# Pair 0's tokens turned on TensorE, and new orders at both ends of a hybrid-layer kernel

## The chip, the cores and the metric

The kernel runs on all 8 cores of one Trainium2 chip. Each core computes 512 of the 4096 tokens of the output; no data pass between cores. The time is that of the slowest core in device microseconds (us).

## The reference

One layer: a normalised projection feeds a gated linear attention (GLA, 4 heads) and a short gated convolution; their output projection is added, then a sigmoid gate times a per-layer embedding, then a last normalisation.

```python
n = rmsnorm(x)
q, k, v, g_gla, a_low, cb, cc, cu, g_conv = split(n @ w_in)
log_a = log_sigmoid(a_low @ w_alpha_up + b_alpha) / 16
# state: S_t = diag(a_t) S_{t-1} + k_t v_t^T, read at the end of each chunk of 64
y_gla = rmsnorm(q . S_end) * silu(g_gla)
y_conv = cb * conv3(cc * cu) * silu(g_conv)
h = x + concat(y_gla, y_conv) @ w_out
h = h + sigmoid(h @ w_ple_gate + b_ple_gate) * (p @ w_ple)
out = rmsnorm(h)
```

## The kernel before

Every product is made to nearly fp32 precision with three products of a cheaper type: a value is split into a high part (a copy rounded to that type, names ending in H) and a low part (the rest, ending in L), and `three` multiplies high by high, high by low and low by high.

**The early part** brings the state up to the core's own tokens. The 3584 tokens ahead are taken in 14 pairs of 2 x 128 tokens, backwards in time; `t` is one half of a pair. Of pair c the kernel needs the tokens twice: turned (`xt_raw`, split into `XTH` and `XTL`), as the stationary side of `keys(c, t)`, and plain (`x_raw`, split into `XH` and `XL`), for the sums of squares and for `outer(p, t, fs)`, the product of decayed keys and tokens that is summed over all pairs (`f` is one of two row halves). Between them lie, for each pair: `keys_out` on ScalarE (`k_sb`, `a_rep`, scaled by the root from `x_square` and `x_norm`), `turn_a` on TensorE (a_rep turned), `a_high` and `a_low` (`aT`), `logits` on TensorE, `logit_parts` on VectorE, `log_sigmoid` on ScalarE, `scans` on VectorE, `decay` on ScalarE (`decT`), `turn_decay` on TensorE, and `decayed_keys` and `split_keys` on VectorE. `KAH` and `KAL` are the split weights of keys and decay, `ka_raw` their source, scaled by `vec`; `wup` is the second decay weight.

All orders are written out by hand, one list for each engine, with semaphores between; each list runs strictly in its order. Those of pairs 0 to 2 are written singly, from pair 3 on a loop runs. `first_keys` handles pair 0 in four quarters of the depth (L530 to L540). DMAs go out on two queues: ScalarE issues the four quarters of `ka_raw` ahead of its first work, SP all others in its list's order. ScalarE copies the high parts of pair 0 and pair 1, VectorE takes the low parts. Idle products of `mean_d` run on TensorE at the start.

**The middle part** (values, states, gates, convolution, output projection) is not touched. **The closing part** makes the gate: 5 tiles `gate0` to `gate4` on all 512 columns, then tiles 5 to 7 on columns 0 to 287 (a) and on 288 to 511 (b). For each, ScalarE takes a sigmoid, VectorE multiplies and adds (`mix`), ScalarE squares (`out_sq`) and scales (`final_scale`), VectorE sums squares (`acc`). TensorE makes the mean of squares (`out_mean`), ScalarE its inverse root as a logarithm and an exponential (`out_root`), VectorE the last products (`scale_out`), SP stores. Sigmoid and logarithm live in two tables of ScalarE, so a table load stands between them.

## Time and profile before

| What | Value |
|---|---|
| median of 3 runs | 494.61 us (492.5 to 509.7) |
| the profiled execution | 494.53 us, span 492.6 us on core 7 |
| spans of the cores | 487.5 to 492.6 us |
| TensorE busy | 473.1 us, 96% of the span |
| VectorE, ScalarE, GpSimd busy | 256.6, 263.5, 146.1 us |

The span runs from the first to the last instruction of the slowest core; the time holds about 2 us more. PE is TensorE, DVE VectorE, ACT ScalarE, SP the engine that issues most DMAs. A share of busy time is an average over parts with different limits, so the parts are read singly.

### The profile page before, as it was taken

Reading aid. Unit: us, or ns where it says so; the run is one execution under the profiler, and the core shown is the slowest. Engines: PE = TensorE matmul, PEld = TensorE weight load, DVE = VectorE, ACT = ScalarE, POOL = GpSimd, SP = SyncE. Lnnn points to the kernel's source line nnn. Section 1 sums busy time; section 2 is a strip of 40 time slices with the busy share of each in tenths; the row PEclk is TensorE's granted clock in tenths of the full one; section 3 lists DMA queues with packets and bytes.
Section 4 is the critical chain, followed back from the end, with each engine's and each line's share of the span. In section 5 each row is a group of like instructions: output and inputs, shape, how many; then the busy total and the mean of one; then the engine's idle time right before and its main releaser. Section 6 shows DMA issues by size and latency. Waiting matters only on the chain.

```text
span 492.6 us, 7159 instructions; the slowest of 8 cores (487.5 to 492.6 us)
## 1 busy us (share of the span) xinstructions
PE 473.1 (96%) x2806; PEld 417.8 (85%) x2806; DVE 256.6 (52%) x375; ACT 263.5 (53%) x463; POOL 146.1 (30%) x81
## 2 busy tenths in 40 slices
PE   8597999999999999999999999999999999999994
PEld 8495888999999998788898798989898888888894
DVE  3467798898999986634405204054613111105645
ACT  3558688887777764756103322382742232455365
POOL 1000000002111111894000333528394577733300
PEclk9788999999999999999999999999999999999998
DMA  7977366765564206210001227422222332333004
GB/s 215 302 276 252 112 239 248 258 214 213 215 214 171 86 1 249 97 44 2 1 1 44 85 86 221 164 87 86 85 87 85 100 115 86 85 107 107 2 0 172
DMA packets 15714, 64.24 MB, mean 130 GB/s; under 512 B 1632, under 2 KB 3904, under 8 KB 11712
## 3 DMA queue, kind: packets, MB, share of 16 engines
q1 hardware_dynamic: 15104, 62.65, 37.6%
q10 hardware_dynamic: 576, 1.11, 0.8%
q8 instruction: 23, 0.38, 0.3%
q14 instruction: 11, 0.09, 0.1%
HBM read 61.67 MB, written 2.10 MB: 129 GB/s over the span
## 4 chain that ended last, share of the span: by engine, by line
PE 75%; DVE 10%; ACT 6%; DMA 4%; issue 3%; SPq 2%; POOL 1%; DVEq 0%; ACTq 0%
PE bank L504 23%; PE bank L505 23%; PE bank L506 23%; DMA x_raw<-x_pre_dram 3%; DVE sig L1230 3%; DVE res L1230 1%; DVE XL L1230 1%; DVE XTL L1230 1%; ACT sig L1186 1%; PE bank L572 1%; ACT out_sq L1194 1%; DVE cum L1310 1%; DMA w_raw<-w_tiles_dram 1%; ACT WH L852 1%; PE bank L552 1%
## 5 line engine op out<-in xcount | busy, mean ns | idle before, releaser
L447 POOL TENSOR_TENSOR WL<-w_raw,WH 128x1024 fp32r<-128x1024 f32 x40 | 98.5, 2471 | 224.7 <-ACT WH L852 224.6
L504 PE MATMUL bank<-NH,WH 128*128 128x512 f32 (+2 forms) x240 | 80.7, 336 | 1.1 <-POOL NL L447 1.1
L505 PE MATMUL bank<-NL,WH 128*128 128x512 f32 (+2 forms) x240 | 80.3, 334 | 0.0
L506 PE MATMUL bank<-NH,WL 128*128 128x512 f32 (+2 forms) x240 | 80.1, 334 | 0.0
L504 PE MATMUL bank<-KAH,XTH 128*128 128x272 f32 x224 | 67.3, 301 | 7.0 <-DVE XTL L1230 4.2
L506 PE MATMUL bank<-KAH,XTL 128*128 128x272 f32 x224 | 66.5, 297 | 0.0
L505 PE MATMUL bank<-KAL,XTH 128*128 128x272 f32 x224 | 66.5, 297 | 0.0
L852 ACT ACTIVATE WH<-w_raw 128x1024 fp32r<-128x1024 f32 x40 | 41.8, 1057 | 30.7 <-DMA w_raw<-w_tiles_dram 30.6
L504 PEld LDWEIGHTS bank<-KAH,XTH 128*128 128x128 f32 x224 | 44.1, 197 | 8.6 <-DVE XTL L1230 4.4
L504 PEld LDWEIGHTS bank<-NH,WH 128*128 128x128 f32 x240 | 45.2, 188 | 6.6 <-POOL NL L447 1.3
L506 PEld LDWEIGHTS bank<-NH,WL 128*128 128x128 f32 x240 | 45.2, 188 | 4.9
L505 PEld LDWEIGHTS bank<-NL,WH 128*128 128x128 f32 x240 | 45.3, 189 | 4.7
L504 PE MATMUL bank<-XH,KDH 128*128 128x512 f32 x112 | 47.0, 420 | 0.9 <-DVE XL L1230 0.9
L505 PE MATMUL bank<-XL,KDH 128*128 128x512 f32 x112 | 44.7, 399 | 0.0
L505 PEld LDWEIGHTS bank<-KAL,XTH 128*128 128x128 f32 x224 | 44.2, 197 | 0.4
L506 PE MATMUL bank<-XH,KDL 128*128 128x512 f32 x112 | 44.5, 398 | 0.0
L506 PEld LDWEIGHTS bank<-KAH,XTL 128*128 128x128 f32 x224 | 44.0, 197 | 0.0
L1230 DVE TENSOR_TENSOR XTL<-xt_raw,XTH 128x1024 fp32r<-128x1024 f32 (+1 forms) x30 | 34.2, 1142 | 12.9 <-ACT XTH L852 12.7
L1230 DVE TENSOR_TENSOR XL<-x_raw,XH 128x1024 fp32r<-128x1024 f32 x28 | 38.4, 1377 | 0.1
L447 POOL TENSOR_TENSOR NL<-xo,NH 128x514 fp32r<-128x514 f32 x8 | 11.8, 1480 | 75.4 <-ACT NH L852 75.4
L865 ACT ACTIVATE squares<-x_raw 128x1024 bf16<-128x1024 f32 x28 | 29.5, 1053 | 0.5
L504 PE MATMUL bank<-HH,WH 128*128 128x512 f32 (+2 forms) x88 | 29.6, 336 | 0.0
(172 smaller groups left out, 967.9 us busy)
## 6 DMA issues: line engine op xcount, KB each, us to landing
w_raw<-w_tiles_dram SPq DMA_DIRECT2D x40, 512.0 KB, 3.5
x_raw<-x_pre_dram SPq DMA_DIRECT2D x13, 1024.0 KB, 5.0
xt_raw<-xt_pre_dram SPq DMA_DIRECT2D x12, 1024.0 KB, 5.4
xo<-x_own_dram SPq DMA_DIRECT2D x2, 1028.0 KB, 8.5
own_tok<-x_tok_dram SPq DMA_DIRECT2D x2, 1024.0 KB, 8.6
wv_raw<-w_v_dram SPq DMA_DIRECT2D x1, 2048.0 KB, 11.6
res<-x_own_dram SPq DMA_DIRECT2D x1, 2048.0 KB, 12.4
ka_raw<-w_ka_dram ACTq DMA_DIRECT2D x4, 272.0 KB, 7.1
```

Of the source, the lines that this page charges most:

```text
L447: pool.tensor_tensor(out_ap, raw_ap, hi_ap.bitcast(F32), ALU.subtract).then_inc(done, 1)
L504: nc.tensor.matmul(out_ap, hi, rhs_hi, start=start, stop=False)
L505: nc.tensor.matmul(out_ap, hi, rhs_lo, start=False, stop=False)
L506: return nc.tensor.matmul(out_ap, lo, rhs_hi, start=False, stop=stop)
L552: mm = nc.tensor.transpose(bank[0:UP, t * P:t * P + P], a_rep[:, t], ident[:])
L572: mm = nc.tensor.transpose(bank[:, at:at + P], decT[:, f, t * P:t * P + P], ident[:])
L852: return nc.scalar.activation(out_ap, in_ap, ACT.Copy, **kw)
L865: nc.scalar.activation(squares[:], x_raw[p % 4][:, t], ACT.Square, accum_out=ssq[:, t:t + 1]).then_inc(x_sq, 1)
L1186: last_read(nc.scalar.activation(sig[m % 2][:, cols], bank[:, 0:cols.stop - cols.start], ACT.Sigmoid, bias=vec[:, V_BG + m:V_BG + m + 1]), ...
L1194: nc.scalar.activation(out_sq[m % 2][:, cols], res[:, m, cols], ACT.Square).then_inc(h2_sq, 1)
L1230: return nc.vector.tensor_tensor(out_ap, a, b, op)
L1310: nc.vector.tensor_tensor_scan(here[:, f, 1:PAIR + 1], z_min[:, f], loga[:, f], start, ALU.add, ALU.subtract).then_inc(scanned, 1)
```

## The change

Pair 0 is no longer loaded turned. Its plain tokens are laid out on the host in four blocks of 256 columns and loaded as four quarters (`x_raw_first`); TensorE turns each quarter with four transposes into one bank (`turn_first`), ScalarE takes the high part out of that bank, VectorE the low part. SP issues these quarters in turn with those of `ka_raw`, behind `vec` and the identity; ScalarE issues none. VectorE makes the high part of pair 1. The lists of TensorE, ScalarE and VectorE for pairs 0 to 2 are in a new order. In the closing part the first root's table load moves ahead of the square of tile 5b, VectorE takes the squares of tiles 6b and 7b, and the last scalings of ScalarE stand behind its last root. Cut to its core:

```diff
-WARM_UP = 12
-FIRST_IDLE, SHORT_IDLE = 8, 4
-END_IDLE = 8
+WARM_UP, SHORT_IDLE = 20, 4
+END_IDLE = 4
...
             sp.dma_start(vec[:], vectors).then_inc(vec_loaded, 16)
-
+            sp.dma_start(ident[:], eye).then_inc(eye_loaded, 16)
+            first_tokens = x_pre[0].rearrange("p t c -> p (t c)").rearrange("p (i t c) -> p i t c", i=4, t=2)
             for i in range(4):
                 k = slice(2 * i, 2 * i + 2)
-                sp.dma_start(xt_raw[0][:, k], xt_pre[0, :, k]).then_inc(xt_first[i], 16)
+                sp.dma_start(x_raw_first[:, i], first_tokens[:, i]).then_inc(x_first[i], 16)
+                sp.dma_start(ka_raw[:, k], w_ka[:, k]).then_inc(ka_first[i], 16)
             for half in range(2):
                 k = slice(4 * half, 4 * half + 4)
                 sp.dma_start(xt_raw[1][:, k], xt_pre[1, :, k]).then_inc(xt_second[half], 16)
-            sp.dma_start(ident[:], eye).then_inc(eye_loaded, 16)
             sp.dma_start(up_raw[:], w_up).then_inc(up_loaded, 16)
-            for t in range(2):
-                sp.dma_start(x_raw[0][:, t], x_pre[0, :, t]).then_inc(x_first[t], 16)
             load_xt(2)
             load_x(1)
...
+            def turn_first(i):
+                name = f"xT{i}"
+                bank = fill(name)
+                pe.wait_ge(x_first[i], 16)
+                for k in range(2):
+                    for t in range(2):
+                        at = k * PAIR + t * P
+                        mm = nc.tensor.transpose(bank[:, at:at + P], x_raw_first[:, i, t, k * P:k * P + P], ident[:])
+                done(mm, name)
+
+            def first_keys(i):
+
+                wait_read(pe, f"xT{i}")
+                for k in range(2 * i, 2 * i + 2):
...
                 for m in (KT - 2, KT - 1):
-                    if (m, half) == (KT - 2, 1):
+                    if (m, half) == (KT - 1, 1):
                         pe.wait_ge(out_rstd, 1)
                         idle(ps[USES["fstat0"][0]], END_IDLE)
                     pe.wait_ge(h2_sq, step_count(m, half))
...
             pe.wait_ge(memsets, 2)
-            idle(ps[3], WARM_UP)
+            idle(ps[7], WARM_UP)
             pe.wait_ge(memsets, 3)
-            idle(ps[3], FIRST_IDLE)
-            pe.wait_ge(first_hi, 1)
-            idle(ps[3], SHORT_IDLE)
-            first_keys()
-            keys(1, 0)
-            keys(1, 1, (0,))
+            pe.wait_ge(eye_loaded, 16)
+            turn_first(0)
+            idle(ps[7], SHORT_IDLE)
+            for i in range(4):
+                if i < 3:
+                    turn_first(i + 1)
+                first_keys(i)
+            keys(1, 0, (0,))
             turn_a(0)
-            keys(1, 1, (1,))
+            keys(1, 0, (1,))
             logits(0)
+            keys(1, 1)
             keys(2, 0)
-            keys(2, 1)
             turn_decay(0)
+            keys(2, 1, (0,))
             turn_a(1)
-            outer(0, 0, (0,))
+            keys(2, 1, (1,))
             logits(1)
-            outer(0, 1, (0,))
-            keys(3, 0)
+            outer(0, 0, (0, 1))
+            outer(0, 1, (0, 1)).then_inc(m_used, 1)
+            turn_decay(1)
+            keys(3, 0, (0,))
             turn_a(2)
-            turn_decay(1)
-            outer(0, 0, (1,))
+            keys(3, 0, (1,))
             logits(2)
-            outer(0, 1, (1,)).then_inc(m_used, 1)
             keys(3, 1)
-            outer(1, 0, (0, 1))
+            outer(1, 0, (0,))
             turn_decay(2)
             for p in range(FIRST_FULL, NPRE):
-                if p > FIRST_FULL:
-                    outer(p - LAG, 0, (0,))
-                else:
-                    outer(p - LAG, 1, (0,))
+                outer(p - LAG, 0, (0,) if p > FIRST_FULL else (1,))
                 turn_a(p)
                 if p > FIRST_FULL:
                     outer(p - LAG, 0, (1,))
-                    outer(p - LAG, 1, (0,))
-                    logits(p)
-                    outer(p - LAG, 1, (1,)).then_inc(m_used, 1)
-                else:
-                    outer(p - LAG, 1, (1,)).then_inc(m_used, 1)
-                    logits(p)
+                outer(p - LAG, 1, (0,))
+                logits(p)
+                outer(p - LAG, 1, (1,)).then_inc(m_used, 1)
...
-            for i in range(4):
-                k = slice(2 * i, 2 * i + 2)
-                act.dma_start(ka_raw[:, k], w_ka[:, k]).then_inc(ka_first[i], 16)
             nc.scalar.preload_act_table_set(LOG_EXP)
             act.wait_ge(vec_loaded, 16)
             for k in range(KT):
-                if k % 2 == 0:
-                    first_high(k // 2)
                 act.wait_ge(ka_first[k // 2], 16)
                 copy(KAH[:, k], ka_raw[:, k], scale=vec[:, V_NORM + k:V_NORM + k + 1]).then_inc(ka_hi, 1)
-            act.wait_ge(up_loaded, 16)
-            copy(wup[:], up_raw[:]).then_inc(up_hi, 1)
-            second_high(0)
-            second_high(1)
+                if k % 2 == 1:
+                    first_high(k // 2)
             act.wait_ge(memsets, 1)
             x_square(0, 0)
             x_square(0, 1)
             x_norm(0)
             keys_out(0, 0)
             keys_out(0, 1)
+            act.wait_ge(up_loaded, 16)
+            copy(wup[:], up_raw[:]).then_inc(up_hi, 1)
             a_high(0)
             x_high(0, 0)
             x_high(0, 1)
+            xt_high(2)
             log_sigmoid(0)
             x_square(1, 0)
             decay(0)
@@ -1065,17 +1076,17 @@
             log_sigmoid(1)
             x_norm(2)
             keys_out(2, 0)
+            decay(1)
             keys_out(2, 1)
-            decay(1)
             a_high(2)
             x_high(1, 0)
             x_square(3, 0)
             xt_high(4)
             log_sigmoid(2)
+            x_high(1, 1)
+            decay(2)
             x_square(3, 1)
-            x_high(1, 1)
             x_norm(3)
-            decay(2)
             keys_out(3, 0)
...
             for m, half, cols, name in gate_steps():
                 gate_sigmoid(m, half, cols, name)
-                if (m, half) == (KT - 2, 1):
-
-                    continue
-                if (m, half) == (KT - 1, 1):
-                    nc.scalar.preload_act_table_set(LOG_EXP)
-                    square_out(KT - 2, half, cols)
-                square_out(m, half, cols)
-                if (m, half) == (KT - 1, 1):
-                    final_scale(KT - 2, half, cols)
-                final_scale(m, half, cols)
-                if W_GATE + 5 + m < N_W:
-                    w_high(W_GATE + 5 + m)
                 if (m, half) == (WHOLE_GATES, 1):
                     nc.scalar.preload_act_table_set(LOG_EXP)
                     out_root(0)
-            out_root(1)
+                elif (m, half) == (WHOLE_GATES + 1, 1):
+                    square_out(WHOLE_GATES, half, cols)
+                    final_scale(WHOLE_GATES, half, cols)
+                elif (m, half) == (KT - 1, 1):
+                    nc.scalar.preload_act_table_set(LOG_EXP)
+                    out_root(1)
+                    final_scale(KT - 2, half, cols)
+                    final_scale(KT - 1, half, cols)
+                else:
+                    square_out(m, half, cols)
+                    final_scale(m, half, cols)
+                if W_GATE + 5 + m < N_W:
+                    w_high(W_GATE + 5 + m)
...
             dve.wait_ge(vec_loaded, 16)
             for k in range(KT):
-                if k % 2 == 0:
-                    first_split(k // 2)
                 dve.wait_ge(ka_hi, k + 1)
                 stt(KAL[:, k], ka_raw[:, k], vec[:, V_NORM + k:V_NORM + k + 1], KAH[:, k].bitcast(F32), ALU.mult,
                     ALU.subtract).then_inc(ka_lo, 1)
-
-            xt_low(1, 0)
-            xt_low(1, 1)
+                if k % 2 == 1:
+                    first_split(k // 2)
+
+            for half in range(2):
+                xt_high(1, half)
+                xt_low(1, half)
             dve.wait_ge(up_hi, 1)
             tt(wup[32:64], up_raw[32:64], wup[32:64].bitcast(F32), ALU.subtract).then_inc(up_lo, 1)
+            a_low(0)
             xt_high(2, 0)
             xt_low(2, 0)
-            a_low(0)
-            xt_high(2, 1)
+            logit_parts(0)
             xt_low(2, 1)
-            logit_parts(0)
+            scans(0)
             make_halo_diag()
             x_low(0, 0)
-            scans(0)
-            xt_high(3, 0)
             decayed_keys(0)
             split_keys(0)
             a_low(1)
             x_low(0, 1)
             logit_parts(1)
+            xt_high(3, 0)
             xt_low(3, 0)
             scans(1)
             xt_low(3, 1)
+            decayed_keys(1)
+            split_keys(1)
             a_low(2)
             xt_high(4, 0)
-            decayed_keys(1)
-            split_keys(1)
             logit_parts(2)
             x_low(1, 0)
+            scans(2)
             xt_low(4, 0)
-            scans(2)
             xt_low(4, 1)
             x_low(1, 1)
...
+            def last_square(m, cols):
+
+                dve.wait_ge(h2_made, step_count(m, 1))
+                dve.wait_ge(acc_made, sum_count(min(m - 2, KT - 3), 1))
+                tt(out_sq[m % 2][:, cols], res[:, m, cols], res[:, m, cols], ALU.mult).then_inc(h2_sq, 1)
...
                 mix(m, half, cols, name)
-                if m < KT - 2:
-                    sum_squares(m, half, cols)
                 if (m, half) == (WHOLE_GATES, 1):
                     scale_out(0, 0)
                     scale_out(0, 1)
+                elif (m, half) == (WHOLE_GATES + 1, 1):
+                    sum_squares(WHOLE_GATES, half, cols)
+                    last_square(m, cols)
+                elif (m, half) == (KT - 1, 1):
+                    last_square(m, cols)
+                elif m < KT - 2:
+                    sum_squares(m, half, cols)
             for half, i in ((0, 2), (1, 0), (1, 1), (1, 2)):
                 scale_out(half, i)
```

ScalarE behind the last KA slices, before: in names a number tells copies of a tile apart, so XTH_55 is pair 0's high part, XTH_56 pair 1's, xt_raw_49 to 51 and XTL_52 to 54 are the three buffers of turned tokens.

```order
L852 ACTIVATE XTH_55<-xt_raw_49 128x512
L852 ACTIVATE KAH<-ka_raw,vec 128x272 x2
L852 ACTIVATE wup<-up_raw 96x256
L852 ACTIVATE XTH_56<-xt_raw_50 128x1024 x2
L865 ACTIVATE squares,ssq<-x_raw_57 128x1024 x2
L871 ACTIVATE ln_x<-ssq,eps 128x2
L879 ACTIVATE rstd<-ln_x 128x2
L880 ACTIVATE rvar<-ln_x 128x2
L852 ACTIVATE k_sb<-bank,rvar 128x256
L852 ACTIVATE a_rep<-bank,rstd 128x3x16
```

After:

```order
L864 ACTIVATE KAH<-ka_raw,vec 128x272 x2
L864 ACTIVATE XTH_55<-bank 128x512
L880 ACTIVATE squares,ssq<-x_raw_first 128x1024 x2
L886 ACTIVATE ln_x<-ssq,eps 128x2
L894 ACTIVATE rstd<-ln_x 128x2
L895 ACTIVATE rvar<-ln_x 128x2
L864 ACTIVATE k_sb<-bank,rvar 128x256
L864 ACTIVATE a_rep<-bank,rstd 128x3x16
L864 ACTIVATE k_sb<-bank,rvar 128x256
L864 ACTIVATE a_rep<-bank,rstd 128x3x16
L864 ACTIVATE wup<-up_raw 96x256
L864 ACTIVATE aT<-bank 96x256
```

The copies of wup and of pair 1 are gone from ahead of the squares.

VectorE from pair 0's last quarter to the first logits, before:

```order
L1230 TENSOR_TENSOR XTL_52<-xt_raw_49,XTH_55 128x512
L1233 SCALAR_TENSOR_TENSOR KAL<-ka_raw,vec,KAH 128x272 x2
L1230 TENSOR_TENSOR XTL_53<-xt_raw_50,XTH_56 128x1024 x2
L1230 TENSOR_TENSOR wup<-up_raw,wup 32x256
L1247 CAST XTH_55<-xt_raw_51 128x1024
L1230 TENSOR_TENSOR XTL_54<-xt_raw_51,XTH_55 128x1024
L1230 TENSOR_TENSOR aT<-bank,aT 32x256
L1247 CAST XTH_55<-xt_raw_51 128x1024
L1230 TENSOR_TENSOR XTL_54<-xt_raw_51,XTH_55 128x1024
L1291 TENSOR_SCALAR z_min<-bank 128x512
L1233 SCALAR_TENSOR_TENSOR loga<-z_min,bank 128x512
```

After:

```order
L1244 SCALAR_TENSOR_TENSOR KAL<-ka_raw,vec,KAH 128x272 x2
L1241 TENSOR_TENSOR XTL_52<-bank,XTH_55 128x512
L1258 CAST XTH_56<-xt_raw_50 128x1024
L1241 TENSOR_TENSOR XTL_53<-xt_raw_50,XTH_56 128x1024
L1258 CAST XTH_56<-xt_raw_50 128x1024
L1241 TENSOR_TENSOR XTL_53<-xt_raw_50,XTH_56 128x1024
L1241 TENSOR_TENSOR wup<-up_raw,wup 32x256
L1241 TENSOR_TENSOR aT<-bank,aT 32x256
L1258 CAST XTH_55<-xt_raw_51 128x1024
L1241 TENSOR_TENSOR XTL_54<-xt_raw_51,XTH_55 128x1024
L1307 TENSOR_SCALAR z_min<-bank 128x512
L1244 SCALAR_TENSOR_TENSOR loga<-z_min,bank 128x512
```

Pair 1's casts come in, one cast of pair 2 goes out, and aT's low part and the logits (z_min, loga) pass parts of pair 2.

ScalarE from the first root's table load to the end, before:

```order
L1223 ACT_TABLE_LOAD
L1204 ACTIVATE r_out<-bank,eps 128x288
L1206 ACTIVATE r_out<-r_out 128x288
L1186 ACT_TABLE_LOAD
L1186 ACTIVATE sig_129<-bank,vec 128x224
L1186 ACTIVATE sig_130<-bank,vec 128x224
L1214 ACT_TABLE_LOAD
L1194 ACTIVATE out_sq_131<-res 128x224
L1194 ACTIVATE out_sq_132<-res 128x224
L852 ACTIVATE res<-res,vec 128x224 x2
L1204 ACTIVATE r_out<-bank,eps 128x224
L1206 ACTIVATE r_out<-r_out 128x224
```

After:

```order
L1222 ACT_TABLE_LOAD
L1215 ACTIVATE r_out<-bank,eps 128x288
L1217 ACTIVATE r_out<-r_out 128x288
L1197 ACT_TABLE_LOAD
L1197 ACTIVATE sig_132<-bank,vec 128x224
L1205 ACTIVATE out_sq_135<-res 128x224
L864 ACTIVATE res<-res,vec 128x224
L1197 ACTIVATE sig_133<-bank,vec 128x224
L1228 ACT_TABLE_LOAD
L1215 ACTIVATE r_out<-bank,eps 128x224
L1217 ACTIVATE r_out<-r_out 128x224
L864 ACTIVATE res<-res,vec 128x224 x2
```

The load stands ahead of the square of 5b, the squares of the last two tiles are gone, and two scalings end the list.

## Rows read from the trace of the kernel before

**Rows 1.** The list of cores: span, and mean granted TensorE clock.
```profile
core 5: 487.5 us, clock 0.995
...
core 7: 492.6 us, clock 0.983
```

**Rows 2.** What TensorE waited for: us in total, times, longest.
```profile
PE bank L504 <- DVE XTL L1230: 4.2, 3, 3.0
PE bank L504 <- DVE KAL L1233: 2.7, 1, 2.7
PE bank L552 <- ACT a_rep L852: 2.1, 2, 1.9
...
PE bank L504 <- DVE XL L1230: 0.9, 1, 0.9
```

**Rows 3.** Windows: length; busy us of PE, PEld, DVE, ACT, POOL; clock; DMA share; GB/s.
```profile
20.00:32.00 12.00, 8.99 (x51) 8.78 (x51) 5.33 (x7) 7.51 (x16) 0.00 (x0) 0.72 0.86 303
40.00:48.00 8.00, 6.52 (x24) 4.89 (x25) 6.22 (x10) 7.07 (x18) 0.00 (x0) 0.79 0.80 273
80.00:190.00 110.00, 110.00 (x711) 100.41 (x710) 97.10 (x129) 85.75 (x174) 11.67 (x7) 1.00 0.46 166
```

**Rows 4.** SP's queue: start, us that one issue took; two issues taken singly.
```profile
2.59 1.61 SPq L393 DMA_DIRECT2D xt_raw<-xt_pre_dram  x1
...
10.27 0.71 SPq L400 DMA_DIRECT2D x_raw<-x_pre_dram  x1
```

**Rows 5.** The same two transfers, list of DMA issues: KB, us from issue to landing.
```profile
xt_raw<-xt_pre_dram SPq DMA_DIRECT2D x1, 256.0 KB, 12.6
...
x_raw<-x_pre_dram SPq DMA_DIRECT2D x1, 512.0 KB, 13.9
```

**Rows 6.** ScalarE in order of time: start, us, line, operation [idle before].
```profile
15.24 0.63 ACT L852 ACTIVATE XTH<-xt_raw 128x512 fp32r<-128x512 f32 x1 [0.18 <-DMA xt_raw<-xt_pre_dram]
15.78 0.92 ACT L852 ACTIVATE KAH<-ka_raw,vec 128x272 fp32r<-128x272 f32 x2
...
22.93 1.06 ACT L865 ACTIVATE squares<-x_raw 128x1024 bf16<-128x1024 f32 x1
...
27.00 0.31 ACT L852 ACTIVATE a_rep<-bank,rstd 128x48 f32<-128x48 f32 x1
```

**Rows 7.** VectorE in order of time, where pair 2 is split.
```profile
26.81 0.69 DVE L1247 CAST XTH<-xt_raw 128x1024 fp32r<-128x1024 f32 x1 [2.05 <-DMA xt_raw<-xt_pre_dram]
27.54 1.23 DVE L1230 TENSOR_TENSOR XTL<-xt_raw,XTH 128x1024 fp32r<-128x1024 f32 x1
```

**Rows 8.** TensorE in order of time: the first of pair 1's key products.
```profile
23.24 0.60 PE L504 MATMUL bank<-KAH,XTH 128*128 128x272 f32 x1 [3.01 <-DVE XTL L1230]
```

**Rows 9.** The chain that ended last, near 70 us: start, us, what.
```profile
67.26 0.70 DVE z_min L1291
...
71.59 0.64 ACT decT L965
...
72.37 0.63 PE bank L572 x4
...
73.23 0.23 PE bank L505
...
79.58 0.12 PE bank L504
```

**Rows 10.** ScalarE in the closing part, in order of time.
```profile
479.30 1.28 ACT L1223 ACT_TABLE_LOAD   x1
...
483.69 1.28 ACT L1214 ACT_TABLE_LOAD   x1
484.99 0.67 ACT L1194 ACTIVATE out_sq<-res 128x224 f32<-128x224 f32 x2
...
486.49 0.45 ACT L1204 ACTIVATE r_out<-bank,eps 128x224 f32<-128x224 f32 x1
```

**Rows 11.** VectorE's last three products, in order of time.
```profile
487.40 2.16 DVE L1230 TENSOR_TENSOR res<-res,r_out 128x448 f32<-128x448 f32 x3 [1.51 <-ACT r_out L1206]
```

More of the change, by code:

```diff
@@ L97, in psum_uses @@
 def psum_uses():
-    order = [(f"k{c}{t}", 2 * (c - 1) + t) for c in (1, 2) for t in range(2)] + [(f"M{f}{half}", 2 * f + half) for f in range(2) for half in range(2)]
+    order = [(f"xT{i}", i) for i in range(4)] + [(f"k1{t}", 2 + t) for t in range(2)] + [(f"M{f}{half}", 2 * f + half) for f in range(2) for half in range(2)]
     for c in range(NCHAIN):
@@ L102, in psum_uses @@
             order += [("q0", 4), ("q1", 5)]
-        order += [(f"k{c}{t}", 4 + t) for t in range(2) if c not in (1, 2)] + [(f"aT{c}", 6), (f"z{c}", 6)]
+        order += [(f"k{c}{t}", 4 + t) for t in range(2) if c != 1] + [(f"aT{c}", 6), (f"z{c}", 6)]
         if c == STAT_PERIOD:
@@ L585, in outer @@
                     for half in range(2):
+                        if p == 0:
+                            i = slice(2 * half, 2 * half + 2)
+                            mm = three(ps[2 * f + half][:].rearrange("p (i c) -> p i c", i=2), KDH[0][:, t, rows],
+                                       KDL[0][:, t, rows], XH_first[:, i, t], XL_first[:, i, t], first, last)
+                            continue
                         cols = slice(half * 512, half * 512 + 512)
@@ L864, in x_square @@
                     act.wait_ge(x_ln, p)
-                nc.scalar.activation(squares[:], x_raw[p % 4][:, t], ACT.Square, accum_out=ssq[:, t:t + 1]).then_inc(x_sq, 1)
+                tokens, spare = x_raw[p % 4][:, t], squares[:]
+                if p == 0:
+                    for i in range(4):
+                        act.wait_ge(x_first[i], 16)
+                    tokens, spare = x_raw_first[:, :, t], spare.rearrange("p (i c) -> p i c", i=4)
+                nc.scalar.activation(spare, tokens, ACT.Square, accum_out=ssq[:, t:t + 1]).then_inc(x_sq, 1)
             def x_norm(p):
```

40 lines of the change are left out of this document (22 added, 18 removed).

## The prediction

> **What bounds the kernel now.** I read the list of cores first. The slowest core, 7, spans 492.6 us and core 5 only 487.5 [rows 1]; all run the same program, so 5 us lie in what differs between cores. Next I read the windows of core 7: from 80 to 190 us TensorE is busy for 110.00 of 110.00 us [rows 3]. There nothing but less TensorE work helps, and the change takes none away. What can be won lies before 80 us and after the last product.
>
> The list of what TensorE waits for shows the early part [rows 2]. In the whole run it waits 4.2 us for XTL, 2.7 for KAL, 2.1 for a_rep and 0.9 for XL, nearly all in the first 75 us. The longest wait ends at 23.24 us, when pair 1's keys begin after 3.01 us idle [rows 8]; so the keys of pair 0 ended at 20.2. The granted clock is the second loss: 0.72 of full speed from 20 to 32 us and 0.79 from 40 to 48 [rows 3], so (0.28 x 12) + (0.21 x 8) = 5.1 us are lost there to the lower of the two levels (1.2 instead of 2.4 GHz). About 0.4 of it falls into the wait before 23.24, so I count 4.7. These stretches begin where TensorE has stood idle for 2 to 3 us shortly before. The DMA engines are 0.86 busy from 20 to 32 us at 303 GB/s: the early part lives on what has landed.
>
> The sum is made on the profiled execution, 494.53 us, of which 492.6 are span; the median of the runs shown is 494.61.
>
> **What the change does at the start.** It removes pair 0's turned tokens (1024 KB) from the stream; the plain tokens take their place ahead of pair 1's. TensorE turns them: 16 turns. Four turns of the same shape take 0.63 us [rows 9], so 2.5 us in all, or 5 at the lower clock. They stand where TensorE now waits for KAL for 2.7 us and before the first keys, so I cost them at nothing; without that cover they cost 2.5 to 5.
>
> When does pair 0's data arrive? In the order of bytes, what must land now up to the last quarter of xt_raw is 20 + 1024 + 1088 KB (vec, xt_raw, ka_raw), and it lands at 2.59 + 12.6 = 15.2 us [rows 4, 5]. After the change it is 20 + 64 + 1024 + 1088 KB, 64 KB more, thus about 15.4; call it A. The weights ka_raw now come through SP's queue too, alternating with the tokens. SP's issues took 0.71 to 1.61 us each here [rows 4]; at 0.71 the last of the eight begins at 1.5 + 7 x 0.71 = 6.5 us, long before its bytes can move. I take the low end, since SP's queue alone fed the engines at 303 GB/s from 20 us on [rows 3]; the other end is a rival below.
>
> From A on, ScalarE scales the last two KA slices (0.92) and copies the last turned quarter (0.63) [rows 6], and VectorE subtracts (0.7, a little over half of the 1.23 for twice the columns [rows 7]): the last 12 key products, 0.125 us each [rows 9], start at A + 2.2 and end at A + 3.7 = 19.1 instead of 20.2. **Gain 1.1.** VectorE then makes pair 1's first half itself, a cast of 0.69 and a subtraction of 1.23 [rows 7], so those keys start at A + 4.1 = 19.5 instead of 23.24. Queued behind these on VectorE stand only wup's and aT's low parts, wanted later.
>
> ScalarE squares pair 0's tokens right after its last turned quarter. From the first square to the second a_rep it takes 22.93 to 27.31, 4.4 us [rows 6], so turn_a(0) is ready at A + 1.5 + 4.4 = A + 5.9; TensorE gets there at A + 4.1 + 1.5 = A + 5.6.
>
> **What waits remain.** Two chains decide. From logits to the finished decay takes 67.26 to 72.23, 5.0 us [rows 9]. From ScalarE's second square to the second a_rep takes the same 4.4 less the first square, 1.06 and 0.2 for its sum: 3.1 us [rows 6]. I set against each what TensorE now does meanwhile (24 key products of 0.12 to 0.13 for each t of a pair, so 3.0 us, and 1.5 for a half of them; 6 outer products of 0.23 for each t and f, so 1.4 us [rows 9]):
> - before pair 1's keys 0.4, at turn_a(0) 0.3 (above);
> - turn_decay(0): 6.0 us of keys cover 5.0; no wait;
> - turn_a(1): 0.6 + 1.5 us against 3.1, since the second square follows the decay on ScalarE: 0.9;
> - turn_decay(1): the whole outer product of pair 0, 5.5, covers 5.0;
> - turn_decay(2): 3.0 + 1.4 against 5.0: 0.6;
> - turn_a(3): 0.6 + 1.4 against 3.1: 1.1.
> Pair 2's turned tokens take the place, in bytes, of the second half of the plain tokens now: 4340 KB ahead and with it, both times. They land at 10.27 + 13.9 = 24.2 [rows 4, 5] instead of 26.8, where VectorE waits for them now [rows 7]. VectorE needs them by about A + 7.1 = 22.5, so what follows is up to 1.7 late; I take 1.5 on this core. Sum of waits: 0.4 + 0.3 + 0.9 + 0.6 + 1.1 + 1.5 = 4.8, against 7.2 now (XTL 4.2, a_rep 2.1, XL 0.9).
>
> For the clock I leave one stretch as from 40 to 48 us: 1.7 lost against 4.7. No wait of over 1.5 us should be left behind pair 0, but pair 0 itself still starts and stops with its quarters.
>
> **Gain at the start:** 1.1 + (7.2 - 4.8) + (4.7 - 1.7) = 6.5 us. Bounds: 3.5, if 3.0 us of waits return; 11.2, if 4.7 more vanish.
>
> Moved at no cost: the copy of wup passes behind pair 0's key outputs, beside the first half of pair 1's keys; without that cover it costs the 0.4 that it takes. Half of pair 2's cast moves to ScalarE, about 1.0 us ahead of log_sigmoid, beside 6 us of keys; if these are late, it costs 1.0. The trace of before has no subtraction of this size that reads a bank; between no difference and twice its 0.7 I take none, as the row of 1.23 is nearest, and only the last of four would show.
>
> **The closing part.** Now the table load for the first root begins at 479.30, behind the square and the scaling of gate 5b, and with a load for the next sigmoids behind that root; the last load begins at 483.69, after the sigmoids of 6b and 7b; the squares follow at 484.99 (0.67), and 0.83 later the last root begins, 486.49 [rows 10]. VectorE's last three products start at 487.40 and take 2.16 [rows 11]. The count of loads stays at three. After the change the first load starts right behind gate 5b's sigmoid, about 1.8 earlier, near 477.5; with two loads of 1.28 and a root of 0.9 (486.49 to 487.40) the sigmoid of 6b runs near 481.0; that of 7b then ends when its bank allows, 483.4 to 483.7. VectorE multiplies, adds and squares (0.4 each: 224 columns at the 1.2 ns that its last 1792 columns take [rows 11], and 0.1), to 484.6 or 484.9, while the last load runs beside it (1.28, to 484.7 to 485.0). With the same 0.83 the last root begins at 485.4 to 485.75 instead of 486.49. **Gain 0.7 to 1.1; I take 1.0.** The scaling of tiles 6 and 7 moves behind the root, about as long as the two squares (0.67); of VectorE's last three products only the third reads them, and the first two take 1.3 of the 2.16. So it is hidden, and costs 0.7 if it isn't. The idle products ahead of the last mean fall from 8 to 4; they end before VectorE's last square in both.
>
> The last load ends at 484.97 and the square starts at 484.99 [rows 10]: a switch costs 1.28 and nothing more here. The Trainium skill's page "ScalarE: Activation LUTs" (What ACT_TABLE_LOAD costs) says that each switch costs a drain as well, 2.66 us together. By that the last switch would end at 486.1 to 486.4 and the closing gain shrink to 0.1 to 0.4, an estimate of 487.8 in all. The rows decide for the short price.
>
> **Sum:** 494.5 - 6.5 - 1.0 = 487.0 us.
>
> **Rivals.**
> - *Better:* the remaining waits of 3.0 that are not DMA (0.4, 0.3, 0.9, 0.6, 1.1, less overlap) and the low-clock stretch vanish as well: 487.0 - 3.0 - 1.7 = 482.3. Core 5 speaks for it: clock 0.995 and 5.1 us less already [rows 1]. Against it: the 3.1 us chain on ScalarE has no cover at two places. Chance 0.24.
> - *ScalarE and VectorE become the bound:* from 80 to 190 us VectorE is busy 97.10 of 110 us [rows 3]. If the early part, squeezed by 6 us, has no slack, old waits return, a_rep's 2.1 and XL's 0.9: 490.0. Chance 0.23.
> - *The change doesn't do what it says:* the quarters land so late that pair 1's keys start as now; only the end gains: 493.5. It has 64 KB more ahead of pair 0's last quarter, which speaks for it; pair 1's shorter path after landing speaks against. Chance 0.06.
> - *Slower, one queue:* if every issue of the eight quarters on SP takes 1.61 us [rows 4], the last begins at 1.5 + 7 x 1.61 = 12.8, and with the same 12.6 to landing arrives at 25.4 instead of 15.4: 487.0 + 10.0 = 497.0. It decides against the change once A passes 15.4 + 7.5 = 22.9. For it: the fourth issue did take 1.61. Against: a later one, of twice the size, took 0.71 [rows 4]. Chance 0.03.
>
> **The numbers.** The forecast holds 0.44, with its own range 484.5 to 489. About 2% (9.9 us, so 484.7) is what a measurement of this kernel can tell from no change. Faster by more: 0.24 and 0.04 of the forecast's low end, 0.28. Slower: 0.03. Within: 0.69. The range 481.8 to 491.0 takes in the forecast, the busy engines and three quarters of the better case, and leaves out 0.06 + 0.03 + 0.06 and some tails.
>
> **What would show it.** On the slowest core after: pair 0's last key product near 19 and pair 1's first near 19.5; TensorE's waits before 75 us at 4 to 5 us behind pair 0, the longest at turn_a; one low-clock stretch behind 20 us; the first table load of the closing part directly behind gate 5b's sigmoid, and 0.8 us from VectorE's last square to the last root. Wrong it would be if the last quarter of ka_raw lands after 19, if ScalarE or VectorE is busy without a break from 20 to 45 us while TensorE waits, or if the last load ends after the last square.

## The result and the profile after

The kernel after takes 486.26 us in the median of its four runs (485.43 to 486.5), the kernel before 493.56 in the median of all four of its own; the ratio is 0.986, with a 95% interval of 0.9843 to 0.9877. That is 6.9 us less (6.1 to 7.7), a change of under 2%. Comparisons, the ratio among them, leave out executions in which the cores of one die ran at a visibly lower clock: one of the kernel before here (509.7 us), and three of five in the experiment without the turns.

| What | Before | After |
|---|---|---|
| the profiled execution | 494.53 us, span 492.6 (core 7) | 486.05 us, span 484.3 (core 0) |
| spans of the eight cores | 487.5 to 492.6 us | 481.1 to 484.3 us |
| TensorE busy from 20 to 48 us, mean of the cores | 22.97 of 28 us | 26.47 of 28 us |
| lost there to the lower clock, mean of the cores | 2.24 us | 0 |
| pair 1's first key product, mean of the cores | 21.39 us | 19.56 us |
| first product on the core's own tokens, mean | 196.59 us | 190.45 us |
| last large product to VectorE's last multiplication, median of the cores | 7.08 us | 5.84 us |

The own tokens' first product is a good landmark: in every kernel here TensorE waits there 1.05 us for GpSimd's NL, and between 80 us and this place it never waits. The head of the kernel gives 6.1 us up to there in the mean of the cores (7.9 between the two slowest), the end 1.2.

Windows of TensorE, first the kernel before on core 7, then the kernel after on core 0, the slowest of each: length; busy us (count); clock; DMA share; GB/s.

```profile
20.00:48.00 28.00, 22.73 (x130) 0.82 0.83 287
```

```profile
20.00:48.00 28.00, 26.65 (x187) 1.00 0.90 314
```

The windows of core 0 after, with all engines as in [rows 3]:

```profile
13.40:16.70 3.30, 3.30 (x17) 3.30 (x16) 1.71 (x4) 0.97 (x4) 0.00 (x0) 0.50 0.85 250
20.00:32.00 12.00, 11.82 (x93) 11.47 (x92) 11.27 (x17) 10.14 (x22) 0.00 (x0) 1.00 0.89 316
40.00:48.00 8.00, 7.33 (x51) 6.56 (x51) 7.00 (x12) 5.10 (x14) 0.00 (x0) 1.00 0.97 346
80.00:190.00 110.00, 110.00 (x691) 99.53 (x690) 95.94 (x126) 82.13 (x165) 12.00 (x8) 1.00 0.50 177
```

Core 0 has one stretch at half clock, in pair 0. Behind 20 us no core has one before the last few microseconds. From 20 to 32 us VectorE now works 11.27 of 12 us, where core 7 before had 5.33, the least of all cores; the means of the cores are 10.63 after and 8.55 before.

TensorE's waits on core 0 in order of time, against [rows 2, 8]:

```profile
22.00 0.36 PE L505 MATMUL bank<-KAH,XTH 128*128 128x272 f32 x1 [0.18 <-DVE XTL L1241]
...
34.17 0.29 PE L562 MATMUL bank<-ident,a_rep 128*96 128x128 f32 x1 [0.32 <-ACT a_rep L864]
34.64 0.31 PE L562 MATMUL bank<-ident,a_rep 128*96 128x128 f32 x1 [0.18 <-ACT a_rep L864]
...
42.99 0.63 PE L582 MATMUL bank<-ident,decT 128*128 128x128 f32 x4 [0.67 <-ACT decT L980]
...
52.31 0.63 PE L582 MATMUL bank<-ident,decT 128*128 128x128 f32 x4 [0.79 <-ACT decT L980]
...
54.79 0.29 PE L562 MATMUL bank<-ident,a_rep 128*96 128x128 f32 x1 [0.47 <-ACT a_rep L864]
55.26 0.32 PE L562 MATMUL bank<-ident,a_rep 128*96 128x128 f32 x1 [0.18 <-ACT a_rep L864]
```

With one of 0.14 for aT, at 57.12, they make 2.9 us behind pair 0. How pair 0 ends shows the chain that ended last, core 0 (start, us, what):

```profile
2.13 8.50 DMA ka_raw<-w_ka_dram
10.72 0.53 ACT KAH L864
...
12.92 0.40 PE bank L505
...
15.70 0.85 PE bank L538 x4
...
18.20 0.45 PE bank L538 x4
18.67 0.61 ACT XTH L864
19.30 0.69 DVE XTL L1241
19.99 0.61 DVE XTH L1258
20.63 1.24 DVE XTL L1241
21.86 0.14 issue
22.00 0.36 PE bank L505
```

On core 0 the chain does not hang on the last quarter's landing but on the first's: from 12.92 TensorE runs without a wait, and the turn of the last quarter, whose tokens landed at 15.1, stands at 18.04 behind the products of the earlier quarters. ScalarE, VectorE and pair 1's split follow that turn. On core 4 it does hang on the last landing: that quarter of ka_raw is there at 15.63, and ScalarE, then TensorE behind VectorE, wait for it.

```profile
15.65 0.93 ACT L864 ACTIVATE KAH<-ka_raw,vec 128x272 fp32r<-128x272 f32 x2 [2.18 <-DMA ka_raw<-w_ka_dram]
```

```profile
17.84 0.39 PE L505 MATMUL bank<-KAH,XTH 128*128 128x272 f32 x1 [1.82 <-DVE XTL L1241]
```

The closing part, ScalarE on core 0, against [rows 10]:

```profile
469.67 0.43 ACT L1197 ACTIVATE sig<-bank,vec 128x224 f32<-128x224 f32 x1
470.11 1.28 ACT L1222 ACT_TABLE_LOAD   x1
471.41 0.50 ACT L1215 ACTIVATE r_out<-bank,eps 128x288 f32<-128x288 f32 x1
...
472.40 1.28 ACT L1197 ACT_TABLE_LOAD   x1
473.70 0.45 ACT L1197 ACTIVATE sig<-bank,vec 128x224 f32<-128x224 f32 x1
...
475.85 1.28 ACT L1228 ACT_TABLE_LOAD   x1
477.85 0.45 ACT L1215 ACTIVATE r_out<-bank,eps 128x224 f32<-128x224 f32 x1 [0.72 <-PE bank L748]
```

The last large product starts at 475.07 and the last root at 477.85, 2.78 us later; before it was 482.46 and 486.49, 4.03.

### The profile page after: what moved, and what is told of

Its sections match the earlier page's. It is cut to its first block, busy times and chain, and to the rows that moved or that the text cites. A ratio compares the mean times of both kernels' runs of the same rounds, so it can differ in the third digit from the quotient of the medians.

```text
span 484.3 us, 7177 instructions; the slowest of 8 cores (481.1 to 484.3 us)
## 1 busy us (share of the span) xinstructions
PE 470.1 (97%) x2814; PEld 415.4 (86%) x2814; DVE 257.0 (53%) x378; ACT 261.0 (54%) x460; POOL 145.3 (30%) x81
## 4 chain that ended last, share of the span: by engine, by line
PE 78%; DVE 8%; ACT 6%; DMA 3%; issue 3%; POOL 1%; SPq 0%; DVEq 0%; ACTq 0%
PE bank L505 24%; PE bank L506 24%; PE bank L507 24%; DVE sig L1241 2%; DMA ka_raw<-w_ka_dram 2%; DVE XTL L1241 2%; DMA w_raw<-w_tiles_dram 1%; PE bank L582 1%; DVE res L1241 1%; ACT sig L1197 1%; ACT out_sq L1205 1%; ACT WH L864 1%; DVE cum L1326 1%; PE bank L705 1%; PE bank L562 1%
## 5 line engine op out<-in xcount | busy, mean ns | idle before, releaser
L507 PE MATMUL bank<-KAH,XTL 128*128 128x272 f32 x224 | 65.2, 291 | 0.0
L505 PEld LDWEIGHTS bank<-KAH,XTH 128*128 128x128 f32 x224 | 42.8, 191 | 2.2 <-DVE XTL L1241 1.2
L506 PEld LDWEIGHTS bank<-KAL,XTH 128*128 128x128 f32 x224 | 42.7, 191 | 0.4
L505 PE MATMUL bank<-XH,KDH 128*128 128x512 f32 x104 | 42.9, 412 | 0.0
L507 PEld LDWEIGHTS bank<-KAH,XTL 128*128 128x128 f32 x224 | 42.7, 191 | 0.0
L506 PE MATMUL bank<-XL,KDH 128*128 128x512 f32 x104 | 41.0, 394 | 0.0
L507 PE MATMUL bank<-XH,KDL 128*128 128x512 f32 x104 | 40.9, 394 | 0.0
L1241 DVE TENSOR_TENSOR XL<-x_raw,XH 128x1024 fp32r<-128x1024 f32 x26 | 36.0, 1389 | 0.1
L1241 DVE TENSOR_TENSOR XTL<-xt_raw,XTH 128x1024 fp32r<-128x1024 f32 x26 | 31.4, 1212 | 0.1
L506 PE MATMUL bank<-HL,WH 128*128 128x512 f32 (+2 forms) x88 | 29.4, 334 | 0.0
## 6 DMA issues: line engine op xcount, KB each, us to landing
wv_raw<-w_v_dram SPq DMA_DIRECT2D x1, 2048.0 KB, 13.4
res<-x_own_dram SPq DMA_DIRECT2D x1, 2048.0 KB, 14.8
```

Source lines behind the costliest of these rows:

```text
L505: nc.tensor.matmul(out_ap, hi, rhs_hi, start=start, stop=False)
L506: nc.tensor.matmul(out_ap, hi, rhs_lo, start=False, stop=False)
L507: return nc.tensor.matmul(out_ap, lo, rhs_hi, start=False, stop=stop)
L1241: return nc.vector.tensor_tensor(out_ap, a, b, op)
```

## The experiments

Times are against the kernel before, measured beside it. The landmarks are means over the eight cores of each profiled execution: pair 1's first key product, the own tokens' first product, and the clock lost from 20 to 48 us (28 times one minus the window's clock).

| Kernel | ratio (95%) | pair 1 | own | clock lost |
|---|---|---|---|---|
| before | 1 | 21.39 | 196.59 | 2.24 |
| after | 0.986 (0.9843 to 0.9877) | 19.56 | 190.45 | 0 |
| closing part alone | 0.9962 (0.9948 to 0.9977) | 21.06 | 196.10 | 1.72 |
| early part alone | 0.9881 (0.9863 to 0.99) | 20.11 | 190.87 | 0 |
| turns alone | 1.0039 (1.0022 to 1.0057) | 22.02 | 198.11 | 3.57 |
| late copy of wup alone | 0.9994 (0.998 to 1.0009) | 19.56 | 195.91 | 0.91 |
| turns and late copy | 0.9995 (0.9979 to 1.0012) | 20.12 | 196.72 | 1.79 |
| after without turns | two runs, 489.74 and 490.08 us | 20.11 | 194.30 | 1.68 |
| before, 20 and 14 idle products | 1.0041 (1.0026 to 1.0056) | 24.27 | 198.90 | 0.07 |
| before, 11 and 7 idle products | 0.9987 (0.9976 to 0.9997) | 21.43 | 195.97 | 0 |
| after, first quarter's parts first | 0.9847 (0.9832 to 0.9861) | 19.57 | 190.49 | 0 |
| after, two queues | 0.9873 (0.9848 to 0.9898) | 20.68 | 190.78 | 0 |
| after, orders moved | 0.9841 (0.9821 to 0.9862) | 19.30 | 189.53 | 0 |
| all of it and VectorE's order | 0.9819 (0.9795 to 0.9843) | 19.70 | 189.43 | 0.21 |

The closing part alone has the early part of before, and the early part alone that of after. Their landmarks still differ, by 0.33 and 0.55 us at pair 1 and by 0.49 and 0.42 at the own tokens, so a difference of half a microsecond between two rows says nothing.

**The two ends apart.** The closing part of the change in the kernel before (the orders of roots, squares and table loads, the last two squares on VectorE, END_IDLE 4), and the kernel after with the closing part of before.

> The kernel before with the closing part of the change alone (the order of roots, squares and table loads, the last two squares on VectorE, END_IDLE 4). Theory: what the closing part gives is the shorter way from the last product to VectorE's last multiplication, 7.1 us in the traces of the kernel before on all eight cores and 5.8 in those of the kernel after, and it is there without the rest: about 1.2 us less than the kernel before, ratio 0.9975, first table load directly behind gate 5b's sigmoid. Rival (each switch of tables costs a drain beside its load): 0.1 to 0.4 us less, ratio 0.999.

> The kernel after with the closing part of before: all that is changed lies before 80 us. Theory: 6 to 8 us less than the kernel before (the eight cores reach the same place at 188 to 192 us instead of 194.6 to 200.2, 6.1 us earlier in the mean and 7.9 on the slowest), ratio 0.984 to 0.988, and with the closing part's 1.2 that makes the whole. Rival (the two parts are not independent, the closing part gains more once the cores are nearer to each other): under 5 us less, ratio over 0.990.

The closing part is worth 1.9 us by the ratio (1.1 to 2.6); in the trace the way from the last product to VectorE's last multiplication is 5.84 us on all cores, as after, so 1.24 of it is shown there. The early part is worth 5.9 (4.9 to 6.8), just short of the 6 to 8 expected. Together 7.8, with the whole at 6.9: they add up within their intervals.

**The turns alone.** Everything of before but pair 0's loads, turns and banks:

```diff
-                sp.dma_start(xt_raw[0][:, k], xt_pre[0, :, k]).then_inc(xt_first[i], 16)
+                sp.dma_start(x_raw_first[:, i], first_tokens[:, i]).then_inc(x_first[i], 16)
+                sp.dma_start(ka_raw[:, k], w_ka[:, k]).then_inc(ka_first[i], 16)
...
-            first_keys()
+            for i in range(4):
+                if i < 3:
+                    turn_first(i + 1)
+                first_keys(i)
             keys(1, 0)
```

> The kernel before with pair 0's plain tokens turned by TensorE, the new loads, and its banks, and with everything else of before: the orders of pairs 1 to 3, ScalarE casting both halves of pair 1, the closing part. Theory (the orders carry the gain): ScalarE reaches pair 1's casts only behind the last turned quarter and the copy of wup, whose bytes now land behind pair 1's, so pair 1's keys wait 2 us or more again, turn_a(1) waits 1.9 as before, a low-clock stretch follows near 37 to 42 us: between 1 us slower and 2 us faster than before. Rival (the shorter stream of bytes carries the gain, as the prediction's first step had it): pair 1's keys begin near 19.5 us and 4 us or more are gained.

It is 1.9 us slower, more than the 1 us allowed for, and the rival falls: the new stream of bytes alone gains nothing. ScalarE, core 0 of this kernel, has pair 0's last quarter at 17.52 and then stands still:

```profile
17.52 0.57 ACT L870 ACTIVATE XTH<-bank 128x512 fp32r<-128x512 f32 x1
20.38 0.42 ACT L870 ACTIVATE wup<-up_raw 96x256 fp32r<-96x256 f32 x1 [2.29 <-DMA up_raw<-w_up_dram]
20.70 1.99 ACT L870 ACTIVATE XTH<-xt_raw 128x1024 fp32r<-128x1024 f32 x2
```

The kernel before has the same wait, 3.86 us on core 7: ScalarE waits for the 96 KB of up_raw, queued behind pair 1's tokens, and only then casts those tokens.

```profile
20.56 0.42 ACT L852 ACTIVATE wup<-up_raw 96x256 fp32r<-96x256 f32 x1 [3.86 <-DMA up_raw<-w_up_dram]
20.89 1.99 ACT L852 ACTIVATE XTH<-xt_raw 128x1024 fp32r<-128x1024 f32 x2
```

**The copy of wup, alone and with the turns.**

```diff
-            act.wait_ge(up_loaded, 16)
-            copy(wup[:], up_raw[:]).then_inc(up_hi, 1)
             second_high(0)
             second_high(1)
+            act.wait_ge(up_loaded, 16)
+            copy(wup[:], up_raw[:]).then_inc(up_hi, 1)
```

> The kernel before with one thing moved: ScalarE's copy of wup stands behind its two casts of pair 1 instead of ahead of them. In the trace of the kernel before ScalarE waits 2.5 us (core 0) and 3.9 (core 7) for up_raw to land and only then casts pair 1, whose bytes are there 1 to 3 us sooner. Theory (that wait, not pair 0's bytes, held pair 1's keys): they begin at 20.2 to 20.6 us on cores 0 and 7 instead of 22.64 and 23.24, the low-clock stretches near 21 to 29 us go away, turn_a(1) still waits 1.9: 2 to 4 us less than before, ratio 0.992 to 0.996. Rival (the wait only moves to pair 0's squares, whose tokens land at 22 to 24 us): turn_a(0) waits as much more as the keys won, and the time is the same.

> The run with pair 0's turns alone again, with ScalarE's copy of wup behind pair 0's key outputs as in the kernel after; the orders of pairs 1 to 3 are still those of before. Theory (two late things hold the start one behind the other, wup's bytes ahead of pair 1's casts and pair 0's tokens ahead of its squares; the turns take away the one, the moved copy the other, and only both together win): pair 1's keys begin near 19.5 to 20 us and turn_a(0) does not wait; turn_a(1) still waits 1.9 us with a low-clock stretch after it. Half of what the early part gave, 2 to 4 us less than the kernel before, ratio 0.992 to 0.996. Rival (the orders behind pair 0 carry it all): 0 to 1 us less, ratio over 0.998.

Pair 1's keys begin at 19.56 us in the mean, as early as in the kernel after, and the time does not change: the rival holds, though the wait shows at logits(0) as well as at turn_a(0). What was won is waited away at the next places. On core 4 of the first of the two, ScalarE's squares now wait for pair 0's tokens, and TensorE for logits(0) and, as before, turn_a(1):

```profile
21.80 1.06 ACT L865 ACTIVATE squares<-x_raw 128x1024 bf16<-128x1024 f32 x1 [2.34 <-DMA x_raw<-x_pre_dram]
```

```profile
PE bank L552 <- ACT a_rep L852: 2.6, 4, 1.9
PE bank L504 <- DVE XTL L1230: 1.9, 2, 1.0
PE bank L504 <- DVE XL L1230: 1.5, 2, 0.9
PE bank L561 <- DVE aT L1230: 1.4, 1, 1.4
```

With the turns the squares no longer wait, yet turn_a(1) still does (2.1 us in all), XTL and XL too, and the time is the kernel before's again. The theory that these two together give half is refuted.

**The orders without the turns.** The kernel after with pair 0's loads of before; first_keys() as before.

> The kernel after without its turns: pair 0's turned tokens are loaded again, its plain ones behind pair 1's, ka_raw from ScalarE's queue, as before; the orders of all three engines for pairs 1 to 3, the late copy of wup and the closing part are those of the kernel after. Theory (the orders carry what was won between 20 and 60 us, and they need pair 0's plain tokens early): pair 1's keys begin near 19.5 to 20.5 us without the turns, but pair 0's squares start when the tokens land, at 20 to 23 us, and turn_a(0), which TensorE now reaches 1.5 us into pair 1's keys, waits 2.5 to 5 us for a_rep; the later waits are as short as in the kernel after: 2.5 to 4 us more than the kernel after, 489 to 490.5 us, ratio to the kernel before 0.991 to 0.995. Rival (the orders carry all, the turns nothing): within 1 us of the kernel after, ratio 0.986 to 0.988. Second rival (the orders are worth nothing without the turns): only the closing part's 1.2 to 1.9 us are left, ratio 0.996 to 0.998.

The two runs, 489.74 and 490.08 us, lie 3 us under their kernel before (492.58 to 493.29) and 3.7 over the kernel after. TensorE on core 5 and its window:

```profile
24.77 0.92 PE L552 MATMUL bank<-ident,a_rep 128*96 128x128 f32 x2 [3.50 <-ACT a_rep L846]
```

```profile
20.00:32.00 12.00, 8.45 (x45) 7.97 (x44) 6.88 (x11) 9.28 (x19) 0.00 (x0) 0.72 0.88 305
```

So the theory holds: turn_a(0) waits 3.50 us here (2.4 to 5.0 on the eight cores), and on seven of them a low-clock stretch goes with it. At the landmark the orders with the late copy give 2.3 us, the turns with the late copy none, all three 6.1. The orders need the early tokens, and the tokens need the orders. What the late copy adds once both are there was not tested.

**The clock by itself.** Idle products in the kernel before, where TensorE waits; no data comes sooner. First with 20 and 14, then:

```diff
             first_keys()
+            idle(ps[7], 11)
             keys(1, 0)
...
             turn_decay(0)
+            idle(ps[4], 7)
             turn_a(1)
```

> The kernel before with TensorE kept busy at its two longest waits: 20 idle products (0.13 us each, 2.6 us) ahead of pair 1's keys, 14 (1.8 us) ahead of turn_a(1); no data comes earlier. Theory (the low clock follows TensorE's waits): the stretches at half clock that begin at 21 to 29 us (cores 2 and 7) and at 37 to 46 us (seven of eight cores) go away, 1.7 us for each; the cores that waited 3 us gain 1.7 to 5, the others gain 1.7 and lose up to 2.6 at the first place, where they waited less: 1.5 to 3.5 us less in all, ratio 0.993 to 0.997. Rival (the clock follows something else, such as the DMA load): the stretches stay and the time is the same or longer.

> The run before with idle products again, with half as many, since 20 took 4.5 us there, 0.22 each: 11 (2.4 us) ahead of pair 1's keys and 7 (1.6 us) ahead of turn_a(1). Theory (the low clock follows TensorE's waits and is part of what the change gave back): no low-clock stretch behind 20 us, as in that run, and 0 to 2 us less than the kernel before, ratio 0.996 to 1.000, against 1.004 there. Rival (the clock plays no part in the time): the same 1.004, or no change that follows the number of idle products.

In both the window from 20 to 48 us is at 0.99 to 1.00 of full speed (2.4 GHz) on every core, on core 7 of the second for example, which was at 0.82 before:

```profile
20.00:48.00 28.00, 24.84 (x180) 1.00 0.84 278
```

So the lower clock there does follow TensorE's waits of 1.9 to 3 us, though not every one: before, core 5 waited 1.89 at turn_a(1) like the others and kept the full clock. With the stretches gone the second kernel's time falls by 0.6 us (0.1 to 1.2), against 2.24 lost by the rows; its landmark, 0.6 sooner, hardly moves more than two executions differ. The 0.6 is net, as the 2.4 us of idle products ahead of pair 1's keys also stand on the five cores that waited 1.6 us or less there. A part is waited away behind it: on core 7 TensorE then waits 0.56 for XL and twice 0.95 for XTL, from 40.7 to 46.0 us, 2.5 together, where it had 1.2 between 46 and 50 us. The first attempt made the kernel 2.0 us slower instead of faster, because I took the count of a row for products; its 20 idle products, expected at 2.6 us, show as

```profile
19.21 4.62 PE L740 MATMUL bank<-mean_d 128*128 128x128 f32 x40
```

two records each, 0.22 us a product from start to start.

**Pair 0 and the queues.** In the kernel after, ScalarE's first_high(0) and VectorE's first_split(0) ahead of the first KAH and KAL; and, apart from it, ka_raw's four issues moved from SP's queue to ScalarE's.

> The kernel after with ScalarE and VectorE making the first turned quarter's two parts ahead of the first KAH and KAL. Theory (pair 0 is bound by TensorE from its first product on, not by its last quarter: 48 products and three turns take 7.1 us behind the first product on cores 0 to 2, 5 and 6, without a wait): the first product comes up to 1.0 us sooner where ka_raw's first quarter lands behind x_raw_first's, the last of pair 0 as much sooner: 0.5 to 1.0 us less than the kernel after, ratio to the kernel before 0.984. Rival (the last quarter's landing sets the end, as the prediction had it): no change, 0.986.

> The kernel after with ka_raw's four quarters issued from ScalarE's queue again. Theory (what lands when follows from the bytes ahead of it and not from the number of queues): the last quarters land where they land in the kernel after, 13 to 16 us, and the time stays, ratio to the kernel before 0.986. Rival (SP's issues are dear): SP's eight issues begin 2 us or more sooner, the first quarters land sooner and up to 2 us are gained, ratio 0.982.

In the first, pair 0's last key product starts 0.64 us sooner in the mean (18.45 against 19.09), and pair 1's first does not move. The order did not give all of the 0.64, as in this execution the last quarter of ka_raw landed 0.41 us sooner too (14.51 against 14.92 in the mean). Theory and rival are both half right: the last product starts at the later of two moments, 7.05 us behind the first product, with two turns between (not three), and 3.7 us behind that landing. In this kernel, the kernel after and the early part alone that is so to 0.3 us on 22 of 24 cores; the other two had a half-clock stretch in pair 0. On four cores VectorE now waits for pair 1's tokens, core 1 the longest:

```profile
19.01 0.69 DVE L1259 CAST XTH<-xt_raw 128x1024 fp32r<-128x1024 f32 x1 [1.58 <-DMA xt_raw<-xt_pre_dram]
```

The time, 0.9847, can't be told from the kernel after's. With two queues the landings move, against the expectation: the last quarter of the weights comes sooner (10.7 to 12.9 us instead of 13.4 to 16.3), the first tokens later (7.7 to 11.2 instead of 5.5 to 8.9). The time again can't be told from the kernel after's, so neither a cost of one queue nor a gain shows. The Trainium skill's page "DMA: Bandwidth & Descriptors" (Issuing engines are not separate DMA queues) says that a second issuing engine saves only issue time, since all DMAs share the 16 engines; the run agrees.

**The waits that are left.** In the kernel after, ScalarE squares earlier, VectorE takes logits and scans ahead of splits, and TensorE makes the whole outer(1, 0) ahead of turn_decay(2). Of the edit, ScalarE and VectorE:

```diff
-            log_sigmoid(0)
             x_square(1, 0)
-            decay(0)
+            log_sigmoid(0)
             x_square(1, 1)
+            decay(0)
...
-            x_low(0, 1)
             logit_parts(1)
+            x_low(0, 1)
+            scans(1)
             xt_high(3, 0)
             xt_low(3, 0)
-            scans(1)
```

> The kernel after with the waits that it still has behind pair 0 worked against: ScalarE squares pair 1's second half ahead of decay(0), pair 3's ahead of decay(2), takes log_sigmoid(1) ahead of the last square of pair 2 and decay(1) ahead of keys_out(2,0); VectorE makes logit_parts(1) ahead of x_low(0,1) and scans(1) ahead of pair 3's splits; the whole outer(1,0) stands ahead of turn_decay(2). Theory (the waits of core 0 at turn_a(1) 0.50, turn_decay(1) 0.67, turn_decay(2) 0.79 and turn_a(3) 0.65 are worth their length): they go, 2.0 to 2.6 us less than the kernel after, so 484 us, ratio to the kernel before 0.980 to 0.982. Rival (the steady stage behind 80 us takes up what is won, since VectorE and ScalarE then run behind there): 0.986, as the kernel after.

> The two runs on the kernel after put together (first quarter's turned parts ahead of KAH; ScalarE's and VectorE's orders of pairs 1 to 3 moved), and VectorE's order mended where the moved version waited anew: x_low(1,0) and x_low(1,1) ahead of pair 4's splits, the second of these behind a_low(3). Theory (that version won only 1 us because 2.4 us of old waits went and 1.9 us of new ones came, for XL at 46.5 and 51.3 us and for aT at 53.4 on core 1): the new waits go too and 1.5 us more are won: 483.5 us, ratio to the kernel before 0.979 to 0.981. Rival (VectorE is the bound between 30 and 60 us, so that an order only moves its waits): 0.984, as the moved version.

The waits for a_rep and decT behind 31 us go, 2.6 us on core 1, and new ones of 1.9 come, so that the landmark gains 0.9 and the time 1.1 by the medians (485.2), half of the 2.0 to 2.6 expected. The interval takes in the ratio of the kernel after, so a gain in time is not shown. These are the new ones, core 1:

```profile
PE bank L505 <- DVE XL L1242: 1.4, 2, 1.1
...
PE bank L571 <- DVE aT L1242: 0.5, 1, 0.5
```

With VectorE's order mended as well, those for XL go, that for aT grows to 0.9, and one of 0.47 for decT comes at 29.12. It has the lowest median here, 484.39 us, 8.9 us under the kernel before (7.7 to 10.1), so whether it is more than 2% faster stays unclear. Its interval and that of the kernel after only touch. But it takes in the rival's 0.984 as well as most of the 0.979 to 0.981 that was expected, so that VectorE's order adds to the moved ones is not shown.

## Why the prediction was right, and where not

- **The total**, 487.0 us, was 0.7 over the measured median, and the gain's two parts came near: 6.5 at the start against 5.9 by the early part alone, 1.0 at the end against 1.24 in the trace. But several steps under the first number failed, with errors of opposite sign (pair 0 and the clock taken too high, the waits that go too low), so that the total came so near is partly luck.
- **Pair 0's end ("A + 3.7 = 19.1").** The landing was about right: the last quarter came between 13.4 and 16.3 us, 14.9 in the mean, instead of 15.4. It does set the end on cores 1, 3, 4, 5 and 7, whose last key product starts 3.7 to 3.9 us behind it. On core 2, 5.4 behind it, the other bound decides, 7.05 us behind the first product: ScalarE's copy of the last quarter waits 0.52 us for the turn, which stands behind products. On core 6 both fall together, and on core 0 half clock for 3.4 us adds 1.56 to both. So the turns, costed at nothing, are on the path on some cores, though four take 0.35 us from start to start and not 0.63; on core 0, the slowest, pair 1 began at 22.00. The gain of 1.1 was too large: the sum set out from core 7, whose last product started at 19.94. In the mean of the cores it started at 19.50, and after at 19.09, so pair 0 ends 0.4 us sooner.
- **Pair 1's start ("19.5").** The mean is 19.56, but the sum did not say what had held it. The wait of 3.01 was ScalarE's for up_raw, ahead of its casts of pair 1. By the lists the change takes it away twice: VectorE makes these casts, and the copy moves, a step taken "at no cost". The copy alone is shown to bring pair 1's keys as early. That this alone is worth no time was in no step.
- **The waits that remain (4.8).** 2.9 on core 0. The late pair-2 tokens (1.5) cost nothing there: VectorE came to them at 24.88, and they landed at 24.6. turn_a(0) did not wait; turn_a(1) waited 0.50 for 0.9, turn_a(3) 0.65 for 1.1, turn_decay(2) 0.79 for 0.6. Missed was turn_decay(1), 0.67 where I had none: from logits(1) at 36.30 to the end of the decay it takes 6.5 us, not 5.0, since VectorE splits pair 0's tokens (1.23) and half of pair 3's in between.
- **The clock (one stretch left, 3.0 won).** No stretch was left behind 20 us, so the forecast was too cautious in number. In price it was too bold: removed alone in the kernel before, the stretches gave 0.6 us, net of the idle products' own time. What they are worth in the kernel after, where less is waited for behind them, is not shown.
- **The closing part.** Order and places came as worked out: the first load right behind gate 5b's sigmoid, the last beside VectorE, and the mean product 0.06 us behind VectorE's last square. The term was small by 0.24, since the last sigmoid ended 0.76 us after the last product's start, not 0.94 to 1.24. A switch cost 1.28 and 0.02 (472.40 to 473.70). The 2.66 of the Trainium skill's page "ScalarE: Activation LUTs" (What ACT_TABLE_LOAD costs) is not seen here, and the measurement decides.
- **The rivals.** *Better* was half right: the clock stretch vanished, waits of 2.9 stayed. That ScalarE and VectorE come to bind shows where the orders are moved, in 1.9 us of new waits for VectorE on core 1, but not at 490 us. *One queue* cost nothing that the time shows.

## What to carry to other kernels

A wait in the profile names the engine that came last, not the one thing that held it: follow it back to an engine that waits for a DMA while work with landed data stands behind it, as ScalarE did for 96 KB. Where several late things stand one behind the other, taking away one can give nothing, as here; count the whole chain before pricing a part, and test parts both alone and left out. A low clock or a wait is sure to cost its length only if nothing behind it waits anyway.

## What was not expected of the hardware

An fp32 product of 128 columns shows as two records, 0.22 us together, while an fp32 turn of the same size is one: 0.35 for four. Of the 16 engines that carry one DMA the last landed 0.6 to 2.3 us behind the median one, over the ten transfers of pairs 0 and 1 and their weights on core 0 after: the last quarter of ka_raw was there at 14.8 us on nine engines and at 16.25 on all.
